# Weighted-value stage of a decoder block's expert mixer: one kind of product for all values, U's low half added on TensorE, and another order of the fetched rows

## The chip, the cores and the metric

The kernel runs on one core of a Trainium2 chip. The metric is the device time of one launch in microseconds (us); lower is better. The kernel before takes 1567.35 us, the median of three runs (1566.92 to 1572.69).

## The reference

A decoder block on 512 tokens of 1024 features: a convolution and an attention branch, then a mixer that retrieves 128 experts for each token out of 16384. The change touches only the mixer's last part.

```python
def chunk(args):
    ht, it, gt = args
    u = eu[it]
    a = jax.nn.gelu(jnp.einsum('ckd,cd->ck', u, ht).astype(jnp.float32), approximate=False) * gt
    return jnp.einsum('ck,ckd->cd', a.astype(ht.dtype), ev[it])
```

Here `it` holds the 128 expert numbers of each token (8 heads, 16 each), `gt` their softmax weights, `eu` and `ev` are tables of 16384 rows of 1024 numbers. All of it is float32.

## The kernel before, in words

The work of the mixer is split by tokens. The first 256 tokens (the dense half) are computed against every expert: for each of the 128 chunks of 128 experts, TensorE forms U times the activations, ScalarE takes the gelu, VectorE multiplies by the gates (zero for experts that a token did not pick), and TensorE adds the product with the V chunk to sums in PSUM. The other 256 tokens (the sparse half, two blocks of 128, t = 0 and 1) get their 128 rows of V by indirect DMA: one fetch brings, for one block, the n-th chosen row of each of 128 tokens (128x1024 numbers, 512 KB), another its 128 coefficients (the gelu values, which an earlier stage spilled to DRAM). VectorE then adds row times coefficient to a sum.

A product of float32 numbers is mostly made of three fp32r products: both operands are split by ScalarE into a rounded high part (`whi`, `phi`) and by VectorE (or GpSimd) into the rest (`wlo`, `plo`), and high x high, low x high and high x low are added.

The stage before this one ends with the U products of the sparse half (lines 1778 to 1780), whose low parts GpSimd makes (L645). The V stage follows; it has 128 steps e = 0 to 127. In each step:

- TensorE: `v_tile(e)`, the products with V chunk e, then `again(e + 2)`, the U products of the dense half two chunks ahead (L1861 and L1863, 16 matmuls). `again` leaves two halves side by side in a PSUM bank: `u_again(e, 0)` and `u_again(e, 1)`, the part that belongs to the activations' low half. `v_tile` has two forms. In even steps (`whole`) both halves of the 1024 columns are three-product sums (`split_products`, lines 1827, 1830, 1833, 12 matmuls). In odd steps the second half of the columns is a plain float32 product of `prod` and `value` (L1843, which stands in the trace as 4 matmul records), and only the first half is split.
- ScalarE: copies U's second half out of PSUM (`ulow`, L960), rounds the U chunk two ahead (L942), gelu of the sum (L968), rounds the product (`phi`, L955), rounds the next V chunk (L949; in odd steps half of it, and copies the other half as it is, L951).
- VectorE: adds the two U halves (`usum`, L1473); adds row block 0 of sparse chunk n into PSUM (L1454, "ps"); product with the gates (`prod`, L1425); low part of U chunk e + 2 (L1432); low part of the product (`plo`, L1468); adds row block 1 into SBUF (L1454, "acc"); low part of the next V chunk (L1463, half as wide ahead of an odd step).
- GpSimd (POOL): nothing but the 512 indirect DMAs, 256 of rows (L687) and 256 of coefficients (L693).
- SyncE issues all other loads.

Which sparse chunk n falls in which step is set by `rows_done(e)`: with BEHIND = 5 and AHEAD = 2 the first is added in step 5 and the last two in step 125, so 7 of the steps between add two. VectorE executes in the written order: where a row is late, everything behind it waits.

GpSimd's order is written out by hand: 8 row fetches (the ring `rows` has 8 buffers, 4 chunks of 2), then 16 coefficient fetches (8 chunks ahead), then a row and a coefficient by turns, and at the end the last 8 rows alone. A row fetch waits for the row 8 before it to be added (`row_added`). VectorE multiplies coefficients by their gates in groups of COEFS = 4 chunks (`scale_coefs`, L1438), ahead of the first of them, and waits there for all 8 fetches of the group.

All fetches wait for `places_ready`, given after VectorE has picked the experts (L1324) and made the lists of row and coefficient numbers (lines 1405 to 1415). After step 1 ScalarE takes the exponentials of the sparse half's scores (`weights_exp(1)`), and after step 3 VectorE normalises them.

```python
def rows_done(e):
    return min(NK, max(0, e - BEHIND) * NK // (NK - BEHIND - AHEAD))
```

Of the kernel before, what the change touches and what calls it, by code (L numbers as in the profile page):

```python
# [22 lines left out]
F32 = mybir.dt.float32  # L23
F32R = mybir.dt.float32r
# [6 lines left out]
P = 128  # L31
# [44 lines left out]
COEFS = 4  # L76
COEF_RING = 8
BEHIND = 5
# [20 lines left out]
def build(nc, x_t, small, w_fg, sub_keys, w_ada, w_front, out_t):  # L99
# [4 lines left out]
    with ExitStack() as ctx:  # L104
# [117 lines left out]
        value = at("value", 22, [P, D - SPLIT], F32)  # L222
        usum = at("usum", 24, [P, 2, HALF], F32)
        ulow = at("ulow", 26, [P, 2, HALF], F32)
# [8 lines left out]
        expert = at("expert", 102, [P, 3, HALF], F32)  # L233
# [31 lines left out]

        def whole(e):

            return e % PAIRED == 0

        def split_width(e):  # L270
            return D if whole(e) else SPLIT

        def halves_left(e):
            return sum(not whole(k) for k in range(e + 1))
# [99 lines left out]
        u_low_taken = sem("u_low_taken")  # L374
        u_first_done = sem("u_first_done")
# [8 lines left out]
        values_ready = sem("values_ready")  # L384
# [7 lines left out]
        token_ready = sem("token_ready")  # L392
        places_ready = sem("places_ready")
# [63 lines left out]
        def _(sp):  # L457
# [21 lines left out]
            def values_load(e, s):  # L479

                if not isinstance(e, int) or e >= RING:
                    if not whole(e - RING):
                        sp.wait_ge(values_ready, halves_left(e - RING))
                    sp.wait_ge(value_lo_ready, e - (RING - 1))
                sp.dma_start(values_in[:, s % RING, :], w_front[C_E + e]).then_inc(values_loaded[s % RING], 16)
# [132 lines left out]
        def _(pool):  # L618
# [63 lines left out]
            def fetch_row(m):  # L682

                n, t, slot = m // PAIR, m % PAIR, m % ROWS
                if m >= ROWS:
                    pool.wait_ge(row_added, m - ROWS + 1)
                g.indirect_dma_start(rows[slot][:, :], None, w_front.rearrange("c p n -> (c p) n"),  # L687
                                     bass.IndirectOffsetOnAxis(row_at[:, t * P + n:t * P + n + 1], 0))\
                 .then_inc(row_in[slot], 16)

            def fetch_coef(m):
                n, t = m // PAIR, m % PAIR
                g.indirect_dma_start(coef[:, t, n:n + 1], None,  # L693
                                     gelu_dram.rearrange("t p g (e o) -> (t p g e) o", o=1),
                                     bass.IndirectOffsetOnAxis(coef_at[:, t * P + n:t * P + n + 1], 0))\
                 .then_inc(coef_in[n // COEFS % COEF_RING], 16)
# [19 lines left out]
        def _(act):  # L716
# [227 lines left out]
            def value_take(e, q, s):  # L944
# [3 lines left out]
                width = split_width(e)  # L948
                a.activation(value_hi[:, s % PAIRED, 0:width], values_in[:, s, 0:width], ACT.Copy).then_inc(value_hi_ready, 1)  # L949
                if not whole(e):  # L950
                    a.activation(value[:, :], values_in[:, s, SPLIT:D], ACT.Copy).then_inc(values_ready, 1)  # L951

            def prod_hi(e, s):
                act.wait_ge(prod_ready, e + 1)
                a.activation(phi[:, s % PAIRED, :], prod[:, s % PAIRED, :], ACT.Copy).then_inc(phi_ready, 1)  # L955

            def v_step(e, q, s, chunk=True, take=True):
# [10 lines left out]
                a.activation(gelu_of(e), usum[:, e % 2, :], ACT.Gelu).then_inc(gelu_done, 1)  # L968
# [8 lines left out]
            group_gelu(NK - 1, NK // RING - 1)  # L977
            value_take(0, 0, 0)
            for e in range(RING):
                v_step(e, 0, e)  # L980
                if e == 1:
                    weights_exp(1)
# [10 lines left out]
        def _(dve):  # L993
# [406 lines left out]
            dve.wait_ge(scat_done, 4 + 2 * GROUPS)  # L1400
            pick_experts(2)
            pick_experts(3, last=True)
            fetched = [picked[:, k, HALF:T] for k in range(3)]
            dve.wait_ge(token_ready, 1)
            v.scalar_tensor_tensor(expert[:, 0, :], fetched[0], float(NK), fetched[1], ALU.mult, ALU.add)
            dve.drain()
            v.tensor_scalar(expert[:, 1, :], expert[:, 0, :], float(C_E * P), None, ALU.add)
            v.tensor_scalar(spill_at[:, :], token[:, :], float(NK * P), None, ALU.mult)
            dve.drain()
            for t in range(PAIR):  # L1410
                some = slice(t * P, (t + 1) * P)
                v.tensor_scalar(expert[:, 2, some], expert[:, 0, some], 1.0, spill_at[:, t:t + 1], ALU.mult, ALU.add)
            dve.drain()
            v.tensor_copy(row_at[:, :], expert[:, 1, :])
            v.tensor_copy(coef_at[:, :], expert[:, 2, :]).then_inc(places_ready, 1)
# [44 lines left out]
            def make_value_lo(e):  # L1460
                dve.wait_ge(value_hi_ready, e + 1)
                width = split_width(e)
                v.tensor_tensor(value_lo[:, e % PAIRED, 0:width], values_in[:, e % RING, 0:width],  # L1463
                                value_hi[:, e % PAIRED, 0:width].bitcast(F32), ALU.subtract).then_inc(value_lo_ready, 1)
# [6 lines left out]
            def add_again(e):  # L1471
# [476 lines left out]
```

## Time and profile before

| what | us |
|---|---|
| median of three runs | 1567.35 |
| the profiled execution, its own time | 1566.16 |
| its span, first to last instruction | 1564.3 |
| PE busy in the span | 1503.9 (96%) |
| DVE busy | 1342.5 (86%) |
| ACT busy | 764.3 (49%) |
| POOL busy | 1065.1 (68%) |

The profiled execution is 1.9 us longer than its span (what lies around the first and the last instruction) and 1.2 us under the median. The V stage runs from about 766 us to 1551 us of the span, half of the kernel. A busy share is an average over stages with different limits, so what bounds this stage is read from its own rows. PE is TensorE, DVE is VectorE, ACT is ScalarE, POOL is GpSimd. In the timeline, a bracket at the end of a row is the idle time ahead of it and what ended that; "issue" means that the engine waited for nothing that the profile shows. A fetch's time on POOL is the making of its transfer, and the data land some microseconds later.

### The profile page before, as it was taken

The page shows a single profiled execution, that of the slowest core. Times are in us where ns is not written, and L with a number is a line of the kernel's source. Part 1 is how long each engine was busy: PE and PEld are TensorE (multiplying, and loading weights), DVE is VectorE, ACT ScalarE, POOL GpSimd, SP SyncE. Part 2 cuts the span into 40 slices and gives each one's busy share as a digit, 9 for nine tenths or more (in the row PEclk, how much of TensorE's full clock was granted, in tenths as well). Part 3 has the DMA queues.
Part 4 walks back from the last instruction along what each step waited for, and adds up shares of the span by engine and source line. Part 5 has one row for each costly group of instructions (what it writes and reads, how often), then busy time and mean ns, then how long its engine had stood idle before and what let it go on. Part 6 is the DMA issues. An engine that isn't in the chain of part 4 may idle for free.

```text
span 1564.3 us, 21531 instructions
## 1 busy us (share of the span) xinstructions
PE 1503.9 (96%) x7040; PEld 1199.9 (77%) x7040; DVE 1342.5 (86%) x2335; ACT 764.3 (49%) x1241; POOL 1065.1 (68%) x732
## 2 busy tenths in 40 slices
PE   7999999999999999999999999899899899898998
PEld 5887778888877888888877777677677677676776
DVE  6497666788998999989789999899898899898998
ACT  4545432433555555554555555454455445454553
POOL 6633223334886777778877788777778777787771
PEclk8999999999999999999999999999999999999999
DMA  9236447222776988989889999999999999999994
GB/s 357 94 98 195 146 160 247 68 82 95 229 246 207 297 279 286 289 287 332 290 307 386 385 358 365 349 365 384 353 386 359 356 363 370 360 377 347 353 388 172
DMA packets 219581, 444.56 MB, mean 284 GB/s; under 512 B 22360, under 2 KB 128984, under 8 KB 219232
## 3 DMA queue, kind: packets, MB, share of 16 engines
q1 hardware_dynamic: 174432, 309.04, 56.9%
q0 software_dynamic: 45056, 134.38, 23.0%
q8 instruction: 46, 0.75, 0.2%
q14 instruction: 47, 0.39, 0.1%
HBM read 407.68 MB, written 35.67 MB: 283 GB/s over the span
## 4 chain that ended last, share of the span: by engine, by line
POOL 38%; issue 31%; PE 13%; DVE 9%; DMA 6%; DVEq 2%; ACT 1%; POOLq 0%; SPq 0%; ACTq 0%
POOL wlo L645 18%; POOL coef L693 10%; POOL rows L687 10%; DMA rows<-w_stream,row_at 5%; PE ps L1861 3%; DVE acc L1454 2%; DVE wlo L1432 2%; DVEq L1444 2%; PE ps L1863 1%; PE ps L1843 1%; PE ps L1613 1%; DVE ps L1454 1%; PE ps L1778 1%; PE ps L1779 1%; PE ps L1780 1%
## 5 line engine op out<-in xcount | busy, mean ns | idle before, releaser
L645 POOL TENSOR_TENSOR wlo<-raw,whi 128x1024 fp32r<-128x1024 f32 x178 | 428.5, 2421 | 295.0 <-ACT whi L724 294.5
L1861 PE MATMUL ps<-acts,whi 128*128 128x512 f32 x1024 | 365.3, 397 | 0.0
L693 POOL DMA_INDIRECT coef<-gelu_spill,coef_at x256 | 305.0, 1192 | 78.0 <-issue 78.0
L687 POOL DMA_INDIRECT rows<-w_stream,row_at x256 | 303.8, 1187 | 79.4 <-issue 73.8
L1863 PE MATMUL ps<-acts,wlo 128*128 128x256 f32 x1024 | 287.0, 280 | 0.0
L724 ACT ACTIVATE whi<-raw 128x1024 fp32r<-128x1024 f32 x176 | 186.2, 1060 | 150.8 <-PE ps L1780 102.9
L1861 PEld LDWEIGHTS ps<-acts,whi 128*128 128x128 f32 x1024 | 192.5, 188 | 46.3
L1778 PE MATMUL ps<-whi,acts 128*128 128x512 f32 x512 | 200.1, 391 | 2.9 <-DVE gate_lo L1347 2.2
L1779 PE MATMUL ps<-wlo,acts 128*128 128x512 f32 x512 | 199.6, 390 | 0.0
L1780 PE MATMUL ps<-whi,acts 128*128 128x512 f32 x512 | 199.2, 389 | 0.0
L1863 PEld LDWEIGHTS ps<-acts,wlo 128*128 128x128 f32 x1024 | 193.1, 189 | 5.0
L1454 DVE SCALAR_TENSOR_TENSOR ps<-rows,coef,ps 128x1024 f32<-128x1024 f32 x126 | 162.3, 1288 | 35.3 <-DMA rows<-w_stream,row_at 26.3
L1454 DVE SCALAR_TENSOR_TENSOR acc<-rows,coef,acc 128x1024 f32<-128x1024 f32 x127 | 162.3, 1278 | 19.4 <-DMA rows<-w_stream,row_at 19.3
L1827 PE MATMUL ps<-whi,phi 128*128 128x512 f32 x384 | 152.0, 478 | 16.9 <-ACT phi L955 16.5
L1432 DVE TENSOR_TENSOR wlo<-raw,whi 128x1024 fp32r<-128x1024 f32 x126 | 153.5, 1218 | 0.0
L1843 PE MATMUL ps<-value,prod 128*128 128x512 f32 x256 | 126.1, 616 | 16.2 <-DVE prod L1425 16.2
L955 ACT ACTIVATE phi<-prod 128x256 fp32r<-128x256 f32 x128 | 53.5, 418 | 177.5 <-DVE prod L1425 177.5
L942 ACT ACTIVATE whi<-raw 128x1024 fp32r<-128x1024 f32 x128 | 134.4, 1050 | 2.9 <-PE ps L1780 2.9
L1463 DVE TENSOR_TENSOR wlo<-values_in,whi 128x1024 fp32r<-128x1024 f32 (+1 forms) x128 | 121.6, 950 | 2.5 <-ACT whi L949 2.3
L1830 PE MATMUL ps<-wlo,phi 128*128 128x512 f32 x384 | 121.9, 399 | 0.0
L1833 PE MATMUL ps<-whi,plo 128*128 128x512 f32 x384 | 121.5, 398 | 0.0
L968 ACT ACTIVATE gout<-usum 128x256 f32<-128x256 f32 x126 | 52.2, 414 | 135.3 <-DVE usum L1473 134.9
(255 smaller groups left out, 2757.3 us busy)
## 6 DMA issues: line engine op xcount, KB each, us to landing
raw<-w_stream SPq DMA_DIRECT2D x304, 512.0 KB, 5.2
values_in<-w_stream SPq DMA_DIRECT2D x128, 512.0 KB, 7.4
ada<-w_ada SPq DMA_DIRECT2D x32, 512.0 KB, 4.1
gelu_spill<-gout SPq DMA_DIRECT2D x64, 256.0 KB, 5.4
gate_spill<-gblock SPq DMA_DIRECT2D x8, 2048.0 KB, 10.3
gates<-gate_spill SPq DMA_DIRECT2D x32, 512.0 KB, 8.9
ada<-w_ada SPq DMA_DIRECT2D x32, 256.0 KB, 7.2
rows<-w_stream,row_at POOLq DMA_INDIRECT x256, 7.1
```

What stands on the lines that cost most here:

```text
L645: g.tensor_tensor(wlo[:, s, :], raw[:, s, :], whi[:, s, :].bitcast(F32), ALU.subtract)\
L687: g.indirect_dma_start(rows[slot][:, :], None, w_front.rearrange("c p n -> (c p) n"), bass.IndirectOffsetOnAxis(row_at[:, t * P + n:t * P ...
L693: g.indirect_dma_start(coef[:, t, n:n + 1], None, gelu_dram.rearrange("t p g (e o) -> (t p g e) o", o=1), bass.IndirectOffsetOnAxis(coef_a ...
L724: a.activation(whi[:, slot, :], raw[:, slot, :], ACT.Copy).then_inc(hi_ready, 1)
L1432: v.tensor_tensor(wlo[:, e % PAIRED, :], raw[:, e % RING, :], whi[:, e % PAIRED, :].bitcast(F32), ALU.subtract).then_inc(u_lo_ready, 1)
L1454: v.scalar_tensor_tensor(total, row, factor, sums[t], ALU.mult, ALU.add).then_inc(row_added, 1)
L1778: mm(out, ahi[:, k, tokens], wh[:, :, n, :], start=k == 0, stop=False)
L1779: mm(out, ahi[:, k, tokens], wl[:, :, n, :], start=False, stop=False)
L1780: last = mm(out, alo[:, k, tokens], wh[:, :, n, :], start=False, stop=k == DK - 1)
L1827: mm(dense_sums(t, half), phi[:, slot, column(t)], vh, start=False, stop=False, skip_group_check=True)
L1861: mm(ps[:, 6 + e % PAIRED, :].rearrange("p (n t) -> p n t", n=2), wh, acts[:, :, k, 0:HALF], start=k == 0, stop=False)
L1863: last = mm(u_again(e, 0), wl, ahi[:, k, 0:HALF], start=False, stop=k == DK - 1)
```

## The change

Four things change in the V stage.

1. TensorE: every step splits both halves of V (`whole` is gone, with the plain float32 product, its operand `value` and the semaphore `values_ready`). ScalarE rounds the whole V chunk in one instruction, and VectorE takes the whole low part.
2. U's second half is no longer added by VectorE. ScalarE's copy `ulow` is now of type fp32r, and TensorE adds it to the first half in PSUM by one product with an identity matrix (`add_low(e + 1)`, between the two halves of `v_tile(e)`). The gelu reads PSUM. ScalarE makes the identity's fp32r copy once.
3. GpSimd's order: the row list is finished first and has its own signal (`rows_placed`); 6 rows, then 8 coefficients (4 chunks), and from then on two rows of chunk n and two coefficients of chunk n + 1 by turns. Coefficients are scaled in groups of 2 chunks. BEHIND is 2, so the first sparse chunk is added in step 2, and the last two still in step 125.
4. The exponentials and the normalising of the sparse half's weights stand ahead of step 0, with a dummy gelu of one element behind the exponentials; the lists of numbers are made by fewer VectorE instructions.

```diff
-COEFS = 4
+COEFS = 2
+FIRST_ROWS = 3
+FIRST_COEFS = 4
 COEF_RING = 8
-BEHIND = 5
+BEHIND = 2
...
-        usum = at("usum", 24, [P, 2, HALF], F32)
-        ulow = at("ulow", 26, [P, 2, HALF], F32)
+        ulow = at("ulow", 24, [P, 2, HALF], F32R)
+        ident_r = at("ident_r", 26, [P, P], F32R)
...
+            def fetch_rows(n):
+
+                for t in range(PAIR):
+                    m = n * PAIR + t
+                    if m >= ROWS:
+                        pool.wait_ge(row_added, m - ROWS + 1)
...
+            pool.wait_ge(rows_placed, 1)
+            for n in range(FIRST_ROWS):
+                fetch_rows(n)
             pool.wait_ge(places_ready, 1)
-            for m in range(ROWS):
-                fetch_row(m)
             for t in range(PAIR):
                 pool.wait_ge(gelu_stored[t], 16 * (NK // RING + 1))
-            ahead = 4 * COEFS
-            for m in range(ahead):
-                fetch_coef(m)
-            for m in range(ROWS, PAIR * NK):
-                fetch_row(m)
-                k = m - ROWS + ahead
-                if k < PAIR * NK:
-                    fetch_coef(k)
+            for n in range(FIRST_COEFS):
+                fetch_coefs(n)
+            for n in range(FIRST_ROWS, NK):
+                fetch_rows(n)
+                if n + FIRST_COEFS - FIRST_ROWS < NK:
+                    fetch_coefs(n + FIRST_COEFS - FIRST_ROWS)
...
+            a.activation(ident_r[:, :], ident[:, :], ACT.Copy).then_inc(ident_ready, 1)
...
-                a.activation(gelu_of(e), usum[:, e % 2, :], ACT.Gelu).then_inc(gelu_done, 1)
+                a.activation(gelu_of(e), u_again(e, 0), ACT.Gelu).then_inc(gelu_done, 1)
...
+            weights_exp(1)
+            a.activation(root_scratch[:, :], eps[:, :], ACT.Gelu)
             value_take(0, 0, 0)
...
+            v.tensor_scalar(row_at[:, :], expert[:, 0, :], float(C_E * P), None, ALU.add).then_inc(rows_placed, 1)
...
-            def add_again(e):
-                dve.wait_ge(u_low_taken, e + 1)
-                v.tensor_tensor(usum[:, e % 2, :], u_again(e, 0), ulow[:, e % 2, :], ALU.add).then_inc(u_added, 1)
...
+            def add_low(e):
+                pe.wait_ge(u_low_taken, e + 1)
+                mm(u_again(e, 0), ident_r[:, :], ulow[:, e % 2, :], start=False, stop=True,
+                   skip_group_check=True).then_inc(u_added, 1)
+
             def v_tile(e, s, final=False):
-                if whole(e):
-                    split_products(e, 1, final)
+                last = split_products(e, 1, final)
+                if final:
+                    last.then_inc(dense_done, 1)
                 else:
-                    pe.wait_ge(prod_ready, e + 1)
-                    pe.wait_ge(values_ready, halves_left(e))
...
+                    add_low(e + 1)
                 split_products(e, 0, final).then_inc(dense_done if final else values_used, 1)
```

Two places show how instructions move. On POOL, the beginning of the fetches (the end of the first 8 rows, the coefficients behind them, and the first of the turns), before:

```order
L687 DMA rows_154<-w_stream,row_at 128x1024
L687 DMA rows_155<-w_stream,row_at 128x1024
L693 DMA coef<-gelu_spill,coef_at 128x1 [waits gelu_stored1,gelu_stored0]
L693 DMA coef<-gelu_spill,coef_at 128x1 x15
L687 DMA rows_148<-w_stream,row_at 128x1024 [waits row_added]
L693 DMA coef<-gelu_spill,coef_at 128x1
L687 DMA rows_149<-w_stream,row_at 128x1024 [waits row_added]
```

And now, in the same place:

```order
L684 DMA coef<-gelu_spill,coef_at 128x1 [waits gelu_stored1,gelu_stored0,places_ready]
L684 DMA coef<-gelu_spill,coef_at 128x1 x7
L678 DMA rows_153<-w_stream,row_at 128x1024
L678 DMA rows_154<-w_stream,row_at 128x1024
L684 DMA coef<-gelu_spill,coef_at 128x1 x2
L678 DMA rows_147<-w_stream,row_at 128x1024 [waits row_added]
```

The number of fetches is the same, 512; the coefficients run 1 chunk ahead of the rows where they ran 4 ahead of them.

On DVE, one step in the middle of the stage, before (the step ends with the full low part of V, the next one with half of it):

```order
L1473 TENSOR_TENSOR usum<-ps,ulow 128x256 [waits u_low_taken]
L1438 TENSOR_TENSOR coef<-coef,gate_of 128x2x4 [waits coef_in3]
L1454 SCALAR_TENSOR_TENSOR ps<-rows_148,coef,ps 128x1024 [waits row_in0]
L1425 TENSOR_TENSOR prod<-gout,gates 128x256 [waits values_used,gelu_done]
L1432 TENSOR_TENSOR wlo<-raw,whi 128x1024 [waits hi_ready]
L1468 TENSOR_TENSOR plo<-prod,phi 128x256 [waits phi_ready]
L1454 SCALAR_TENSOR_TENSOR acc<-rows_149,coef,acc 128x1024 [waits row_in1]
L1463 TENSOR_TENSOR wlo<-values_in,whi 128x1024 [waits value_hi_ready]
```

And now:

```order
L1424 TENSOR_TENSOR coef<-coef,gate_of 128x2x2 [waits coef_in6]
L1440 SCALAR_TENSOR_TENSOR ps<-rows_147,coef,ps 128x1024 [waits row_in0]
L1411 TENSOR_TENSOR prod<-gout,gates 128x256 [waits values_used,gelu_done]
L1418 TENSOR_TENSOR wlo<-raw,whi 128x1024 [waits hi_ready]
L1453 TENSOR_TENSOR plo<-prod,phi 128x256 [waits phi_ready]
L1440 SCALAR_TENSOR_TENSOR acc<-rows_148,coef,acc 128x1024 [waits row_in1]
L1448 TENSOR_TENSOR wlo<-values_in,whi 128x1024 [waits value_hi_ready]
```

The `usum` instruction is gone, the low part of V is full in every step, and the scaling comes in every second chunk with half the columns.

## Rows read from the trace of the kernel before

**Rows 1.** POOL, waits from 700 us on: for what, us in total, times, longest.

```profile
POOL rows L687 <- DVE ps L1454: 4.0, 13, 0.3
```

**Rows 2.** DVE, waits from 780 us on, the two longest in total.

```profile
DVE ps L1454 <- DMA rows<-w_stream,row_at: 26.3, 24, 2.7
DVE acc L1454 <- DMA rows<-w_stream,row_at: 19.3, 14, 4.1
```

**Rows 3.** Timeline of POOL, first and 505th fetch: start us, us, what, idle before.

```profile
766.39 1.13 POOL L687 DMA_INDIRECT rows<-w_stream,row_at  x1 [1.65 <-DVE coef_at L1415]
...
1519.46 1.23 POOL L687 DMA_INDIRECT rows<-w_stream,row_at  x1 [0.30 <-issue]
```

**Rows 4.** Busy time in two stretches: us, PE, PEld, DVE, ACT, POOL, clock, DMA share, GB/s.

```profile
850.00:900.00 50.00, 50.00 (x239) 39.53 (x238) 48.51 (x64) 26.25 (x48) 39.78 (x34) 1.00 1.00 383
1400.00:1500.00 100.00, 92.80 (x420) 71.25 (x419) 88.22 (x114) 47.32 (x85) 79.50 (x67) 0.95 0.96 359
```

**Rows 5.** Timeline of PE, two steps: products with V and the first matmul behind them.

```profile
1201.79 1.88 PE L1843 MATMUL ps<-value,prod 128*128 128x512 f32 x4
...
1204.89 0.39 PE L1861 MATMUL ps<-acts,whi 128*128 128x512 f32 x1
...
1207.70 0.64 PE L1827 MATMUL ps<-whi,phi 128*128 128x512 f32 x2
...
1210.48 0.39 PE L1861 MATMUL ps<-acts,whi 128*128 128x512 f32 x1
```

**Rows 6.** Page's costliest groups: busy us, mean ns | idle before, releaser.

```profile
L693 POOL DMA_INDIRECT coef<-gelu_spill,coef_at x256 | 305.0, 1192 | 78.0 <-issue 78.0
...
L1863 PE MATMUL ps<-acts,wlo 128*128 128x256 f32 x1024 | 287.0, 280 | 0.0
...
L1863 PEld LDWEIGHTS ps<-acts,wlo 128*128 128x128 f32 x1024 | 193.1, 189 | 5.0
```

**Rows 7.** Timeline of POOL, three fetches in a row.

```profile
862.75 1.50 POOL L687 DMA_INDIRECT rows<-w_stream,row_at  x1 [0.31 <-issue]
864.56 1.23 POOL L693 DMA_INDIRECT coef<-gelu_spill,coef_at  x1 [0.30 <-issue]
866.09 0.94 POOL L687 DMA_INDIRECT rows<-w_stream,row_at  x1 [0.30 <-issue]
```

**Rows 8.** Timeline of DVE at the same time.

```profile
862.22 1.22 DVE L1432 TENSOR_TENSOR wlo<-raw,whi 128x1024 fp32r<-128x1024 f32 x1
863.36 0.42 DVE L1468 TENSOR_TENSOR plo<-prod,phi 128x256 fp32r<-128x256 f32 x1
863.69 1.28 DVE L1454 SCALAR_TENSOR_TENSOR acc<-rows,coef,acc 128x1024 f32<-128x1024 f32 x1
864.89 0.68 DVE L1463 TENSOR_TENSOR wlo<-values_in,whi 128x512 fp32r<-128x512 f32 x1
865.76 0.43 DVE L1473 TENSOR_TENSOR usum<-ps,ulow 128x256 f32<-128x256 f32 x1 [0.20 <-ACT ulow L960]
...
866.52 1.29 DVE L1454 SCALAR_TENSOR_TENSOR ps<-rows,coef,ps 128x1024 f32<-128x1024 f32 x1
```

**Rows 9.** Timeline of DVE, the last rows: starts of three steps.

```profile
1527.42 1.29 DVE L1454 SCALAR_TENSOR_TENSOR ps<-rows,coef,ps 128x1024 f32<-128x1024 f32 x1 [0.52 <-DMA rows<-w_stream,row_at]
...
1533.26 1.29 DVE L1454 SCALAR_TENSOR_TENSOR ps<-rows,coef,ps 128x1024 f32<-128x1024 f32 x1
...
1538.57 1.29 DVE L1454 SCALAR_TENSOR_TENSOR ps<-rows,coef,ps 128x1024 f32<-128x1024 f32 x1
```

**Rows 10.** Timeline of DVE, ahead of the first fetch: the row numbers' first instruction.

```profile
762.46 2.43 DVE L1407 TENSOR_SCALAR expert<-expert 128x256 f32<-128x256 f32 x1
```

**Rows 11.** Timeline of PE (first product with V) and of ACT (a table load).

```profile
772.93 0.70 PE L1827 MATMUL ps<-whi,phi 128*128 128x512 f32 x2
...
777.30 1.28 ACT L908 ACT_TABLE_LOAD   x1
```

**Rows 12.** The coefficient fetches from 900 to 1500 us, issue to landing.

```profile
DMA to landing us min/median/max: 4.0/6.0/7.8
```

More of the change, by code:

```diff
@@ L263, in ada_tile @@
             return ada1[:, q * DK // 2 + k // 2, k % 2 * 2 * QW:(k % 2 + 1) * 2 * QW]
[L266 to L274, printed above, removed]
         sums = [ps[:, 4:6, :].rearrange("p b n -> p (b n)"), acc[:, 1, :]]
@@ L698, in _, with fetch_coefs @@
+            def fetch_coefs(n):
+                for t in range(PAIR):
+                    g.indirect_dma_start(coef[:, t, n:n + 1], None,
+                                         gelu_dram.rearrange("t p g (e o) -> (t p g e) o", o=1),
+                                         bass.IndirectOffsetOnAxis(coef_at[:, t * P + n:t * P + n + 1], 0))\
+                     .then_inc(coef_in[n // COEFS % COEF_RING], 16)
             for e in range(POOL_LO):
                 lo_part(C_E + e, e)
+            pool.wait_ge(rows_placed, 1)
@@ L947, in value_take @@
                     act.wait_ge(values_used, e - (PAIRED - 1))
[L948 to L951, printed above, removed]
+                a.activation(value_hi[:, s % PAIRED, :], values_in[:, s, :], ACT.Copy).then_inc(value_hi_ready, 1)
             def prod_hi(e, s):
@@ L1461, in make_value_lo @@
                 dve.wait_ge(value_hi_ready, e + 1)
-                width = split_width(e)
-                v.tensor_tensor(value_lo[:, e % PAIRED, 0:width], values_in[:, e % RING, 0:width],
-                                value_hi[:, e % PAIRED, 0:width].bitcast(F32), ALU.subtract).then_inc(value_lo_ready, 1)
+                v.tensor_tensor(value_lo[:, e % PAIRED, :], values_in[:, e % RING, :],
+                                value_hi[:, e % PAIRED, :].bitcast(F32), ALU.subtract).then_inc(value_lo_ready, 1)
             def prod_lo(e):
@@ L1484, in _ @@
                 prod_lo(e)
-                if e == 3:
-                    weights_normed(1)
-                    dve.drain()
-                    v.tensor_copy(gate_of[:, :, :].rearrange("p t n -> p (t n)"), fetched[2])
-                    dve.drain()
                 for n, t in due[1:]:
@@ L1834, in split_products @@
                 return last
+            def add_low(e):
+                pe.wait_ge(u_low_taken, e + 1)
+                mm(u_again(e, 0), ident_r[:, :], ulow[:, e % 2, :], start=False, stop=True,
+                   skip_group_check=True).then_inc(u_added, 1)
             def v_tile(e, s, final=False):
[L1837 to L1846 removed]
+                last = split_products(e, 1, final)
+                if final:
+                    last.then_inc(dense_done, 1)
+                else:
+                    add_low(e + 1)
                 split_products(e, 0, final).then_inc(dense_done if final else values_used, 1)
             def again(e, s):
[L1851 to L1854 removed]
+                pe.wait_ge(gelu_done, NK + 1 + e)
                 if not isinstance(e, int) or e >= POOL_LO:
@@ L1871, in _ @@
                 again(e, e)
+            pe.wait_ge(ident_ready, 1)
+            add_low(0)
             for e in range(NK - PAIRED):
```

53 lines of the change are left out of this document (14 added, 39 removed).

## The prediction

> **What bounds the kernel now.** I read the waits first. From 700 us on POOL waits for almost nothing: 4.0 us in all for VectorE to free a row buffer [rows 1], and 0.3 us of issue ahead of each fetch, which no engine causes (78.0 us for 256) [rows 6]. VectorE waits 45.6 us in 38 pieces for rows to land [rows 2]. So in the V stage the engine that others wait for is POOL, though it is the one that computes nothing: it makes 512 fetches back to back from 766.39 us on. The first 504 take 1519.46 - 766.39 = 753.1 us [rows 3], **1.494 us each**, so a chunk (2 rows, 2 coefficients) costs 5.98 us.
>
> Then the stretches [rows 4]: from 850 to 900 us PE has no gap, since POOL began ahead and the 8 row buffers still hold what it fetched; from 1400 to 1500 PE is busy 92.8 of 100. TensorE's own pace: an odd V product takes 1204.89 - 1201.79 = 3.10 us, `again` 1207.70 - 1204.89 = 2.81, an even V product 1210.48 - 1207.70 = 2.78 [rows 5], so two steps take 11.50 and one 5.75 us. That is 0.23 us faster than POOL's chunk. DMA moves 383 GB/s in the first stretch and 359 in the second [rows 4], so in the second it is below what it can do.
>
> **Why a fetch takes 1.49 us** decides the case. A fetch is 0.94 us on its own plus 0.30 of issue, but the mean is 1.192 busy [rows 6]. Lay POOL's timeline over VectorE's [rows 7, 8]. The fetch of 862.75 begins while VectorE forms a low part (both inputs in SBUF), which hands over at 863.36; 0.90 later, at 864.25, the fetch ends. That of 864.56 begins within the row addition into `acc` (SBUF again), which hands over at 864.89, and takes 1.23. That of 866.09 begins beside `usum`, which reads PSUM, and takes 0.94. So a fetch that begins during a VectorE instruction with two SBUF inputs waits until that ends; then it needs 0.90. The mean wait is 1.192 - 0.945 = 0.247 us.
>
> The Trainium skill (SBUF — State Buffer, Who interferes with whom) says that a VectorE instruction with two SBUF inputs holds the port that GpSimd reads through, as an exclusive lock, and the trace agrees; the same list infers that `tensor_tensor` does not hold up descriptor generation, and the trace shows 0.56 us of hold-up behind one [rows 7]. By that inference the fetches would not feel the change on VectorE, and the sum below would be without its third term, 6.6 us faster than before.
>
> **The change part by part.**
>
> *V as three products, identity product.* Each step becomes 2.81 + 2.78 plus the added matmul. The trace has none alone. Low bound: the 256-column matmul in `again` costs what is left of an 8th of 2.81 (0.35), about 0.12. High bound: no overlap at all, 0.28 of its own and 0.19 of weight load, 0.47 [rows 6]. Nearest is the first, same shape and type: 5.71 a step, against 5.75. With PE off the path, I count **0**. With the high bound 6.06 a step, 128 of them from 775 end at 1551, where the stage ends now, so even that fits.
>
> *ScalarE* loses one of two instructions for odd chunks, and waits for `add_low` before the gelu. That stands 1.4 us into `v_tile(e)`, and the gelu's product is wanted 4.3 us later: **0**. *VectorE* loses `usum` (0.42 a step) and gains 1.14 - 0.60 = 0.54 in every second (0.60 is the half width's 0.68 less the 0.08 by which such an instruction overlaps the next; 1.14 is as long as a full U part takes, 863.36 - 862.22) [rows 8]: its steps were 5.84 and 5.31 [rows 9] and become 5.42 each, plus about 0.13 a chunk of scaling. It stays under 5.98: **0** directly.
>
> *Start.* The row list is ready where the first of several instructions ended, at 762.46 + 2.43 = 764.89 [rows 10]. With the 0.30 that lay between the last list and the first fetch, POOL begins at 765.2 instead of 766.4: **-1.2 us**. Six row fetches take about 8 us, and the spilled gelus, needed then, land some 5 us after 767; at worst the wait eats the 1.2. The exponentials moved ahead of step 0 cost ScalarE two table loads of 1.28 [rows 11] ahead of the first V chunk's rounding, of which a little is hidden: the first V product goes from 772.9 to about 775.3. What hides it is TensorE's slack: 128 steps of 5.71 from 775.3 end at 1506. Without that cover it would cost the 2.4. The first row addition is in step 2, near 787; the fetch that waits for it is the 19th, at 765.2 + 18 x 1.4 = 790: no stall, with 3 us to spare.
>
> *Order of fetches.* Before, the last fetch that VectorE waits for is the 505th (row block 0 of chunk 124) [rows 3]; its step 123 starts at 1527.42 and step 125 at 1538.57 [rows 9]. From there to the span's end are 1564.3 - 1538.6 = 25.7 us. Now chunks 126 and 127 are scaled as a group, and the group is complete with the 510th fetch, the last coefficient: 509 fetches after the first, plus 6.0 to land [rows 12] and 0.3. At an unchanged 1.494 that is 765.2 + 760.5 + 6.3 = 1532.0, 6.6 us earlier than 1538.6 (the start is in it). The reason: coefficients fetched far ahead no longer push back the rows, and VectorE is less behind at the end.
>
> *Price of a fetch.* Time in which VectorE holds POOL off, per two steps: before, 2 x (0.34 + 1.13 + 0.34 + 1.20) + 1.14 + 0.60 = 7.76 us (durations from start to start) [rows 8]; now 8.30, 7% more, while `usum`, free for POOL, is gone. Bounds: nothing (fetches fall beside free instructions as now), or as the square of each instruction's length (a fetch at a random moment waits half of what it meets), 12% more, 15 us. I take it proportional, between them: 0.247 x 0.07 = 0.017 us a fetch, x 509 = **+8.7 us**.
>
> Sum: -6.6 + 8.7 = +2.1 us against the profiled execution's 1566.16 us: 1568.3, and since that execution lies 1.2 under the median, the median would be 1569.5. I put **1568 us**, no change that can be told (0.5%, 7.8 us, is about what a measurement of this kernel can tell).
>
> **Rivals.**
>
> *Fetches fall into step with VectorE (faster).* The pattern of 1.50, 1.23, 0.94 [rows 7] and one more of 0.95 takes, with four times 0.30, 5.82 us, just a VectorE step of 5.84: the two lock together. Now every step is alike (5.42 of work, stretched to PE's 5.71), where before 5.84 and 5.31 took turns. If four fetches fit each step, a fetch costs 1.43, and 509 end at 765.2 + 727.9 + 6.3 = 1499; the stage then ends with TensorE, about 1506 + 14 = 1520 and the time is near 1525. A partial hold, at 1.47 for each, gives 1568 - 0.04 x 509 = 1548. For it: regular steps. Against it: the scaling in every second chunk, and the wait there, which break the rhythm. It decides below 1.492.
>
> *Fetches fall in the wrong place (slower).* The longest wait, a fetch that begins just as the full low part of V begins, costs 1.13; there is now such an instruction in every step, not in every second, and the group's wait for its last coefficient sets VectorE to start right behind a fetch each time. If one fetch more per two chunks (of 8) meets it, at 2.03 instead of 1.23, each fetch is 0.1 dearer: +50 us, 1618; if it is so in a third of the stage, 1585. It decides above 1.522. For it: 8.30 of 11.96 us held. Against: today the mean wait is 0.247 us, well under what such meetings give, so the two engines mostly find their gaps.
>
> *Nothing moves* because the bound is the memory system: 359 to 383 GB/s, DMA share 0.96 to 1.00 [rows 4]. The bytes are the same, so the time is 1566 to 1568. Against it: the loads of raw and values are never waited for.
>
> **Numbers.** Forecast and "nothing moves", within 0.5%: 0.48. In step, by more than 0.5%: 0.28, most of it partial. Wrong place: 0.24. The range goes from 1549 (the partial hold) to 1584 (the third of the stage); bounds of the fetch's price alone give 1560 to 1575.
>
> **What the profile after would show.** POOL gapless from 765 to some 1540, mean fetch near 1.21 us busy; VectorE's waits moved from the row additions to the scaling (L1424), on coefficients, in every second chunk; PE steps of 5.71 where nothing waits and its waits grown to about 50 us; the first V product near 775. I am wrong if POOL shows gaps, if PE has none, or if the mean fetch is under 1.17 or over 1.24.

## The result

The changed kernel takes 1522.26 us, the median of 8 runs (1518.29 to 1526.91), beside 1567.14 for the kernel before: a ratio of 0.9716, with a 95% interval of 0.9696 to 0.9736. It is 45 us faster. The time lies below the range of the forecast (1549 to 1584), and next to the rival "fetches fall into step with VectorE", which gave 1525.

### The profile page after: what moved, and what is told of

Read it like the earlier page. It is cut to its first block, busy times and chain, and to the rows that moved or that the text cites. A ratio compares the mean times of both kernels' runs of the same rounds, so it can differ in the third digit from the quotient of the medians.

```text
span 1518.7 us, 21852 instructions
## 1 busy us (share of the span) xinstructions
PE 1485.2 (98%) x7296; PEld 1235.7 (81%) x7296; DVE 1334.5 (88%) x2237; ACT 767.9 (51%) x1179; POOL 1024.4 (67%) x732
## 4 chain that ended last, share of the span: by engine, by line
PE 59%; POOL 28%; issue 8%; DVE 2%; DMA 1%; ACT 1%; DVEq 0%; SPq 0%; ACTq 0%; POOLq 0%
POOL coef L684 15%; POOL rows L678 13%; PE ps L1756 8%; PE ps L1757 8%; PE ps L1758 8%; PE ps L1505 5%; PE ps L1507 5%; PE ps L1506 5%; PE ps L1836 4%; PE ps L1805 2%; PE ps L1808 2%; PE ps L1811 2%; PE ps L1770 2%; PE ps L1838 2%; PE ps L1639 1%
## 5 line engine op out<-in xcount | busy, mean ns | idle before, releaser
L678 POOL DMA_INDIRECT rows<-w_stream,row_at x256 | 265.1, 1036 | 77.9 <-issue 77.9
L1805 PE MATMUL ps<-whi,phi 128*128 128x512 f32 x512 | 164.1, 402 | 7.0 <-ACT phi L942 7.0
L1448 DVE TENSOR_TENSOR wlo<-values_in,whi 128x1024 fp32r<-128x1024 f32 x128 | 155.8, 1217 | 6.9 <-ACT whi L938 6.8
L1808 PE MATMUL ps<-wlo,phi 128*128 128x512 f32 x512 | 161.6, 397 | 0.0
L1811 PE MATMUL ps<-whi,plo 128*128 128x512 f32 x512 | 159.6, 393 | 0.0
L938 ACT ACTIVATE whi<-values_in 128x1024 fp32r<-128x1024 f32 x128 | 134.5, 1051 | 4.6 <-PE ps L1811 2.2
L949 ACT ACTIVATE ulow<-ps 128x256 fp32r<-128x256 f32 x128 | 49.0, 383 | 139.8 <-PE ps L1838 139.6
```

The source lines that it names most:

```text
L678: g.indirect_dma_start(rows[m % ROWS][:, :], None, w_front.rearrange("c p n -> (c p) n"), bass.IndirectOffsetOnAxis(row_at[:, t * P + n:t ...
L1805: mm(dense_sums(t, half), phi[:, slot, column(t)], vh, start=False, stop=False, skip_group_check=True)
L1808: mm(dense_sums(t, half), phi[:, slot, column(t)], vl, start=False, stop=False, skip_group_check=True)
L1811: last = mm(dense_sums(t, half), plo[:, slot, column(t)], vh, start=False, stop=final, skip_group_check=True)
```

## The profile after

The profiled execution took 1520.55 us with a span of 1518.7. From the page of the changed kernel, its busy line and its two groups of fetches (busy us, mean ns, idle before and its releaser):

```profile
PE 1485.2 (98%) x7296; PEld 1235.7 (81%) x7296; DVE 1334.5 (88%) x2237; ACT 767.9 (51%) x1179; POOL 1024.4 (67%) x732
...
L684 POOL DMA_INDIRECT coef<-gelu_spill,coef_at x256 | 302.9, 1183 | 79.6 <-issue 77.9
L678 POOL DMA_INDIRECT rows<-w_stream,row_at x256 | 265.1, 1036 | 77.9 <-issue 77.9
```

Before, a coefficient took 1.192 us [rows 6] and a row about as much:

```profile
L687 POOL DMA_INDIRECT rows<-w_stream,row_at x256 | 303.8, 1187 | 79.4 <-issue 73.8
```

Now a row fetch takes 1.036 and a coefficient 1.183, 1.110 on the mean, and with the 0.30 of issue about 1.41 us a fetch, where it was 1.494 from start to start. POOL is still never idle for another engine in the V stage. What has gone is the waiting behind it. The waits of VectorE from 780 us on (us in total, times, longest):

```profile
DVE coef L1424 <- DMA coef<-gelu_spill,coef_at: 10.5, 4, 4.8
DVE prod L1411 <- ACT gout L957: 2.5, 1, 2.5
```

45.6 us of waiting for rows [rows 2] became 10.5 us of waiting for coefficients, in 4 pieces, the longest before the first addition. The windows of the changed kernel (columns as in rows 4) show TensorE without a gap in two stretches, in the later of which it was busy 92.8 of 100 us before [rows 4], and DMA at 393 to 399 GB/s:

```profile
850.00:900.00 50.00, 50.00 (x256) 42.18 (x255) 48.45 (x59) 26.51 (x44) 39.25 (x36) 1.00 1.02 399
1400.00:1480.00 80.00, 80.00 (x407) 67.43 (x406) 77.66 (x91) 44.73 (x71) 62.88 (x57) 1.00 1.01 393
```

It isn't without gaps everywhere. Behind two of the steps in which VectorE adds two chunks (the extra additions begin at 1133.87 and 1314.81 us), the next coefficients come late, TensorE idles up to 2.0 us, and its step takes 9.52 and 9.58 us instead of 5.7. The first of them:

```profile
1135.00:1145.00 10.00, 8.01 (x35) 6.43 (x34) 7.67 (x10) 3.87 (x7) 7.87 (x8) 0.88 0.93 335
```

The granted clock is 0.88 there and 1.00 in the 10 us before. The kernel before shows more of this, its longest stretch here:

```profile
1430.00:1455.00 25.00, 18.09 (x75) 13.43 (x74) 19.12 (x25) 8.03 (x15) 20.12 (x17) 0.80 0.90 316
```

No run separates what the clock costs from the wait that comes ahead of its fall.

**How the fetches fall now.** The timelines of POOL and of VectorE in the changed kernel, one step (start us, us, what):

```profile
1207.01 1.22 POOL L684 DMA_INDIRECT coef<-gelu_spill,coef_at  x1 [0.31 <-issue]
1208.53 0.94 POOL L678 DMA_INDIRECT rows<-w_stream,row_at  x1 [0.30 <-issue]
1209.78 0.94 POOL L678 DMA_INDIRECT rows<-w_stream,row_at  x1 [0.30 <-issue]
1211.03 1.42 POOL L684 DMA_INDIRECT coef<-gelu_spill,coef_at  x1 [0.30 <-issue]
1212.75 1.22 POOL L684 DMA_INDIRECT coef<-gelu_spill,coef_at  x1 [0.31 <-issue]
```

```profile
1206.12 1.28 DVE L1440 SCALAR_TENSOR_TENSOR acc<-rows,coef,acc 128x1024 f32<-128x1024 f32 x1
1207.32 1.22 DVE L1448 TENSOR_TENSOR wlo<-values_in,whi 128x1024 fp32r<-128x1024 f32 x1
1208.63 0.16 DVE L1424 TENSOR_TENSOR coef<-coef,gate_of 128x4 f32<-128x4 f32 x1
1208.87 1.29 DVE L1440 SCALAR_TENSOR_TENSOR ps<-rows,coef,ps 128x1024 f32<-128x1024 f32 x1
1210.07 0.42 DVE L1411 TENSOR_TENSOR prod<-gout,gates 128x256 f32<-128x256 f32 x1
1210.40 1.22 DVE L1418 TENSOR_TENSOR wlo<-raw,whi 128x1024 fp32r<-128x1024 f32 x1
1211.54 0.42 DVE L1453 TENSOR_TENSOR plo<-prod,phi 128x256 fp32r<-128x256 f32 x1
1211.87 1.27 DVE L1440 SCALAR_TENSOR_TENSOR acc<-rows,coef,acc 128x1024 f32<-128x1024 f32 x1
1213.07 1.22 DVE L1448 TENSOR_TENSOR wlo<-values_in,whi 128x1024 fp32r<-128x1024 f32 x1
```

The fetch of 1207.01 begins within the addition into `acc`, gets its turn at 1207.32, when the low part of V starts, and ends 0.91 later; with 0.30 of issue the next starts at 1208.53, 1.21 us after the low part did. The full low part is 1.13 long (from start to hand-over), so it has been over for 0.08 us, and the fetch takes 0.94. So does the second, since the addition into PSUM holds nothing off. The third meets the low part of U, the fourth the next addition into `acc`, and from there it repeats. Four fetches fit a step exactly, and two of them are not held off at all. This goes on through the stage: of the 476 stretches of 8 fetches from the 25th fetch on (each begins one fetch later than the last), 309 take 11.25 to 11.27 us, VectorE's two steps of 5.51 and 5.75, and 66 take 11.43 or 11.44, TensorE's two of 5.70 and 5.73.

**How they fell before.** The same two timelines in the kernel before, in a stretch that the forecast did not look at:

```profile
1387.44 1.23 POOL L687 DMA_INDIRECT rows<-w_stream,row_at  x1 [0.30 <-issue]
1388.97 0.94 POOL L693 DMA_INDIRECT coef<-gelu_spill,coef_at  x1 [0.30 <-issue]
1390.22 1.10 POOL L687 DMA_INDIRECT rows<-w_stream,row_at  x1 [0.30 <-DVE ps L1454]
1391.62 1.17 POOL L693 DMA_INDIRECT coef<-gelu_spill,coef_at  x1 [0.30 <-issue]
1393.09 2.02 POOL L687 DMA_INDIRECT rows<-w_stream,row_at  x1 [0.30 <-issue]
```

```profile
1387.77 0.68 DVE L1463 TENSOR_TENSOR wlo<-values_in,whi 128x512 fp32r<-128x512 f32 x1
1388.37 0.41 DVE L1473 TENSOR_TENSOR usum<-ps,ulow 128x256 f32<-128x256 f32 x1
1388.88 1.29 DVE L1454 SCALAR_TENSOR_TENSOR ps<-rows,coef,ps 128x1024 f32<-128x1024 f32 x1
1390.08 0.42 DVE L1425 TENSOR_TENSOR prod<-gout,gates 128x256 f32<-128x256 f32 x1
1390.41 1.22 DVE L1432 TENSOR_TENSOR wlo<-raw,whi 128x1024 fp32r<-128x1024 f32 x1
1391.55 0.42 DVE L1468 TENSOR_TENSOR plo<-prod,phi 128x256 fp32r<-128x256 f32 x1
...
1393.08 1.22 DVE L1463 TENSOR_TENSOR wlo<-values_in,whi 128x1024 fp32r<-128x1024 f32 x1
```

Here the low part is the half one, over after 0.60 us. The next fetch still comes 1.20 after its start, so 0.60 of the free time is gone; the second fetch (1390.22) no longer fits and meets `prod`, the third begins behind the low part of U, and the fourth starts at 1393.09, 0.01 us after a full low part has begun, and waits all of it: 2.02 us. Fetches of more than 1.8 us: 34 of the 488 from the 25th on before, 1 of 488 now. Over all 488, what the fetches took beyond 0.945 us each was 121 us before and is 78 now. Of the 43 us between, 25 come from fetches that began under the full low part of V (26.4 us of it before, 1.1 now), 11 from those under `prod` and `plo` (11.4 and 0.4), and 10 from those under the low part of U (53.7 and 43.5); the additions into `acc` take 5 more.

## The experiments

After the result the theory, called S in the expectations, was: the length of VectorE's instructions between two fetches decides whether POOL keeps step; the order of the fetches matters little, and the load of TensorE or VectorE is not what the 45 us are. The rivals: O, the new order of fetches puts them in the gaps; L, the load (of VectorE above all) is the bound.

**One part of the change each.** First the new order of fetches alone, on the kernel before (the exponentials and the normalising move ahead by one and two steps with it):

```diff
-COEFS = 4
+COEFS = 2
+FIRST_ROWS = 3
+FIRST_COEFS = 4
-BEHIND = 5
+BEHIND = 2
...
+            for n in range(FIRST_ROWS, NK):
+                fetch_rows(n)
+                if n + FIRST_COEFS - FIRST_ROWS < NK:
+                    fetch_coefs(n + FIRST_COEFS - FIRST_ROWS)
```

> The kernel before with only the new order of fetches (two rows, two coefficients by turns, coefficients one chunk ahead, scaled in groups of 2, first addition in step 2; the weights are normalised after step 1 instead of 3). Theory S (the length of VectorE's step decides: four fetches fit a step of 5.5 us or more in gaps of its SBUF work; before, steps of 5.84 and 5.31 us alternate and the short one throws POOL out of step): the steps still alternate, so only a small gain, about 1550 to 1560 us, mean fetch still 1.17 us busy or more. Theory O (the order puts the fetches in the gaps): most of the gain, 1520 to 1530 us.

Measured: 1556.94 us, ratio 0.9944 (0.9928 to 0.9961). The mean fetch is (1.225 + 1.138) / 2 = 1.18 us busy. VectorE's only wait of size moved to the scaling, as forecast:

```profile
DVE coef L1439 <- DMA coef<-gelu_spill,coef_at: 38.1, 32, 4.0
```

Then the other way round, the changed kernel with the old order, groups of 4 and BEHIND = 5:

```diff
-COEFS = 2
-FIRST_ROWS = 3
-FIRST_COEFS = 4
+COEFS = 4
 COEF_RING = 8
-BEHIND = 2
+BEHIND = 5
...
-            for n in range(FIRST_ROWS, NK):
-                fetch_rows(n)
...
+            for m in range(ROWS, PAIR * NK):
+                fetch_row(m)
+                k = m - ROWS + ahead
+                if k < PAIR * NK:
+                    fetch_coef(k)
```

> The changed kernel with the old order of fetches, scaling in groups of 4 and first addition in step 5. Theory S: VectorE's steps are even (5.51 us), so four fetches fit each and nearly all of the gain stays, 1518 to 1530 us. Theory O: the gain is gone, 1560 to 1570 us.

Measured: 1524.73 us, ratio 0.9735 (0.9716 to 0.9754), mean fetch 1.10 us. Rival O falls: with the old order nearly all of the gain stays.

The changed kernel with `usum` on VectorE again:

```diff
+            def add_again(e):
+                dve.wait_ge(u_low_taken, e + 1)
+                v.tensor_tensor(usum[:, e % 2, :], u_again(e, 0), ulow[:, e % 2, :], ALU.add).then_inc(u_added, 1)
...
-                    add_low(e + 1)
...
-            add_low(0)
```

> The changed kernel with U's second half added by VectorE again (no identity product). VectorE's step becomes about 5.85 to 5.95 us, each step. Theory S: VectorE is now the bound, 128 steps of 5.9 plus scaling, so about 1555 to 1570 us, POOL still in step with it (or waiting). Theory O: 1525 to 1535 us, since VectorE's own load would not matter.

Measured: 1559.07 us, ratio 0.9957 (0.9944 to 0.9970). Its two groups of fetches, and what VectorE waits for:

```profile
L685 POOL DMA_INDIRECT coef<-gelu_spill,coef_at x256 | 325.7, 1272 | 79.7 <-issue 77.9
L679 POOL DMA_INDIRECT rows<-w_stream,row_at x256 | 279.7, 1092 | 78.0 <-issue 77.1
...
DVE coef L1425 <- DMA coef<-gelu_spill,coef_at: 6.8, 7, 2.1
```

VectorE hardly waits, so POOL keeps up, but VectorE's steps are now 5.84 us, 6.09 with the scaling, and the stage goes at that pace. The mean fetch is 1.18 us here, all but what it was before the change, and 388 of the 476 stretches of 8 fetches take 11.92 to 11.94 us, VectorE's two steps together. So where the two are in step, the price of a fetch is not POOL's own but a quarter of VectorE's step, here and in the changed kernel.

The identity product alone, on the kernel before, with the odd halves still plain float32:

```diff
-            def add_again(e):
-                dve.wait_ge(u_low_taken, e + 1)
-                v.tensor_tensor(usum[:, e % 2, :], u_again(e, 0), ulow[:, e % 2, :], ALU.add).then_inc(u_added, 1)
...
+            def add_low(e):
+                pe.wait_ge(u_low_taken, e + 1)
+                mm(u_again(e, 0), ident_r[:, :], ulow[:, e % 2, :], start=False, stop=True,
+                   skip_group_check=True).then_inc(u_added, 1)
```

> The kernel before with only the identity product: usum gone, odd V halves still a plain float32 product, so VectorE's steps are 5.4 and 4.9 us by turns. Theory S: less work on VectorE, but the short steps leave no room for four fetches; POOL stays the bound with a mean fetch near 1.17 busy, 1545 to 1560 us. Theory L (VectorE's total work is what bounds, less of it is faster): 1525 us or less.

Measured: 1553.03 us, ratio 0.9926 (0.9898 to 0.9955). VectorE has 0.42 us less to do in each step and still waits for rows (block 0, and 8.6 us ahead of block 1), and now for the gelu too; the mean fetch is 1.16 us:

```profile
DVE ps L1457 <- DMA rows<-w_stream,row_at: 43.2, 40, 3.2
DVE prod L1428 <- ACT gout L971: 32.3, 48, 3.8
```

This run alone says less than the others: its TensorE has the identity product on top of the plain float32 one, so its steps are longer than in either kernel (see the run with both changes below).

**More work on VectorE.** On the kernel before, V's low part in full width in every step (and ScalarE's rounding, from which it is taken); in odd steps half of it is used by nobody:

```diff
-                width = split_width(e)
-                v.tensor_tensor(value_lo[:, e % PAIRED, 0:width], values_in[:, e % RING, 0:width],
-                                value_hi[:, e % PAIRED, 0:width].bitcast(F32), ALU.subtract).then_inc(value_lo_ready, 1)
+                v.tensor_tensor(value_lo[:, e % PAIRED, :], values_in[:, e % RING, :],
+                                value_hi[:, e % PAIRED, :].bitcast(F32), ALU.subtract).then_inc(value_lo_ready, 1)
```

> The kernel before with the full width of V rounded on ScalarE and the full low part formed on VectorE in every step, used or not (odd halves still multiplied as plain float32): 64 times 0.54 us more on VectorE, nothing less. Theory S: VectorE's steps are even at 5.84 us, so the fetches keep step: 1550 to 1562 us, faster than before although more is done. Theory L: slower, by up to 34 us, 1575 to 1600.

Measured: 1555.28 us, ratio 0.9922 (0.9894 to 0.9951). 35 us of useless work on the second busiest engine make the kernel 12 us faster. VectorE's waits for rows shrink from 45.6 us to 6.8:

```profile
DVE acc L1453 <- DMA rows<-w_stream,row_at: 3.5, 3, 1.4
DVE ps L1453 <- DMA rows<-w_stream,row_at: 3.3, 6, 0.9
```

**Less work on VectorE.** The changed kernel with a narrower low part, in two widths:

```diff
+                width = D - 128 if e >= 2 else D
-                v.tensor_tensor(value_lo[:, e % PAIRED, :], values_in[:, e % RING, :],
-                                value_hi[:, e % PAIRED, :].bitcast(F32), ALU.subtract).then_inc(value_lo_ready, 1)
+                v.tensor_tensor(value_lo[:, e % PAIRED, 0:width], values_in[:, e % RING, 0:width],
+                                value_hi[:, e % PAIRED, 0:width].bitcast(F32), ALU.subtract).then_inc(value_lo_ready, 1)
```

> The changed kernel with VectorE's low part of V only 896 of 1024 columns wide from step 2 on (left out: the low parts of the last 128 columns, which stay stale): 0.13 us less work on VectorE in each step, 128 steps. Theory S (a fetch released at the start of the low part ends 0.90 us later and the next starts 0.30 after that, at 1.20, so the low part has to be over by then, and only then do two fetches fit the free time behind it, 1.37 us long): the low part now ends 0.2 us before that, the second fetch falls into prod, and the next ones end up at the start of the low part and wait a whole one, so POOL costs more per fetch: 1545 to 1570 us, slower by 25 us or more although less is computed. Theory L (VectorE's and TensorE's loads bound the changed kernel): no slower, 1505 to 1523 us.

> The same with 992 of 1024 columns (the low parts of the last 32 columns left out): 0.03 us less work in each step. Theory S: the next fetch starts 0.10 us into the free time of 1.37 us, the second at 1.35, still in it, so nothing is lost: 1515 to 1524 us. Theory L: the same within 2 us, 1515 to 1523. Only the pair with 896 columns tells them apart: a cliff between the two widths speaks for S.

Measured: with 896 columns 1568.75 us, ratio 1.0012 (0.9991 to 1.0032), all of the gain gone; with 992 columns 1521.49, ratio 0.9708 (0.9680 to 0.9735), all of it there. The edit between the two is 96 columns, 0.10 us in a step. In the kernel with 896 columns, POOL and then VectorE:

```profile
1209.81 1.16 POOL L678 DMA_INDIRECT rows<-w_stream,row_at  x1 [0.31 <-issue]
1211.28 1.91 POOL L684 DMA_INDIRECT coef<-gelu_spill,coef_at  x1 [0.30 <-issue]
```

```profile
1210.07 1.28 DVE L1440 SCALAR_TENSOR_TENSOR acc<-rows,coef,acc 128x1024 f32<-128x1024 f32 x1
1211.27 1.09 DVE L1449 TENSOR_TENSOR wlo<-values_in,whi 128x896 fp32r<-128x896 f32 x1
```

The fetch of 1211.28 starts 0.01 us after the low part and waits all of it. The kernel with 992 columns shows how near the edge lies, POOL and then VectorE again:

```profile
1204.98 0.94 POOL L678 DMA_INDIRECT rows<-w_stream,row_at  x1 [0.30 <-issue]
```

```profile
1205.00 0.44 DVE L1411 TENSOR_TENSOR prod<-gout,gates 128x256 f32<-128x256 f32 x1
```

The second free fetch starts 0.02 us ahead of `prod`, in time.

The changed kernel with the half low part in odd chunks, as wide as it was before the change:

```diff
+                width = D if e % 2 == 0 or e < 2 else SPLIT
```

> The changed kernel with the low part of V only 512 of 1024 columns wide in every odd chunk (left out: the low parts of those chunks' second half), as wide as VectorE did it before the change, while TensorE still makes all its products: 64 times 0.54 us less on VectorE. Theory S: in every second step the low part is over 0.6 us before the next fetch starts, the fetches lose step, 1530 to 1550 us, slower than the changed kernel by 8 us or more though less is computed. Theory L: no slower than the changed kernel, 1510 to 1523 us.

Measured: 1545.40 us, ratio 0.9843 (0.9806 to 0.9879): 23 us slower than the changed kernel, though VectorE does 35 us less. Rival L falls with these runs: less work was slower, and useless work faster. VectorE's load is the bound only where its step is longer than the 5.7 us that TensorE needs, as in the run with `usum` put back.

**POOL out of the way.** The kernel before without coefficient fetches from chunk 16 on:

```diff
-                if k < PAIR * NK:
+                if k < PAIR * 16:
                     fetch_coef(k)
...
-                dve.wait_ge(coef_in[b % COEF_RING], 16 * PAIR * COEFS * (b // COEF_RING + 1))
+                if b < 4:
+                    dve.wait_ge(coef_in[b % COEF_RING], 16 * PAIR * COEFS * (b // COEF_RING + 1))
...
+            v.memset(coef[:, :, 16:], 1.0)
```

> The kernel before without the coefficient fetches from chunk 16 on (left out: those coefficients are set to 1, and the scaling doesn't wait for them), so POOL has 224 of its 512 fetches less, while VectorE, ScalarE and TensorE have the same work. If POOL's fetches are what the kernel before loses against the changed one: the stage goes at TensorE's 5.75 us a step, 1515 to 1525 us, VectorE waiting for no row. If VectorE's own work costs it: still above 1545.

Measured: 1518.96 us, ratio 0.9697 (0.9667 to 0.9726). With POOL idle between fetches, VectorE waits for no row, and the stage goes at TensorE's pace:

```profile
1400.00:1480.00 80.00, 79.89 (x374) 62.25 (x373) 78.06 (x103) 43.68 (x78) 45.90 (x29) 1.00 1.02 397
```

So making the fetches at POOL's pace, and what came of it, cost the kernel before 48 us. The changed kernel comes within about 3 us of this run with all its fetches. Its TensorE step is a little shorter, 5.71 us on the mean where this one has 5.75, so the two don't divide the same 48 us exactly.

**Both changes of VectorE's step, nothing else.** The identity product and the full low part on the kernel before (the edits of the fourth and the fifth experiment together):

> The kernel before with the two changes of VectorE's step and nothing else: the identity product instead of usum, and the full low part of V in every step (used or not); the odd halves of V stay plain float32 products, order of fetches and all else as before. Theory S: POOL keeps step, most of the gain is there. TensorE's step is then 5.71 and, in odd steps, 3.10 + 0.12 + 2.81 = 6.03 us, mean 5.87, so 128 of them are 20 us more than at 5.71: 1525 to 1542 us. If the three-product form matters by itself for POOL: above 1550.

Measured: 1535.89 us, ratio 0.9795 (0.9767 to 0.9823). Its TensorE, at the starts of an odd V product, of the next even one and of the next odd one:

```profile
1199.93 1.88 PE L1844 MATMUL ps<-value,prod 128*128 128x512 f32 x4
...
1205.97 0.64 PE L1823 MATMUL ps<-whi,phi 128*128 128x512 f32 x2
...
1211.71 1.88 PE L1844 MATMUL ps<-value,prod 128*128 128x512 f32 x4
```

6.04 and 5.74 us, mean 5.89. From the first to the last product with V TensorE idles 3.0 us in all, so it is the bound here, which is why the three-product form, at 5.71 on the mean, is worth something in the changed kernel.

**Two attempts at more.** Groups of 4 chunks in the changed kernel, to save every second scaling:

```diff
-COEFS = 2
+COEFS = 4
 FIRST_ROWS = 3
-FIRST_COEFS = 4
+FIRST_COEFS = 7
```

> The changed kernel with coefficients scaled in groups of 4 chunks instead of 2 and fetched 4 chunks ahead of their rows (7 chunks first instead of 4): every third and fourth step loses 0.24 us of scaling on VectorE, so its steps are 5.51, 5.51, 5.51 and 5.75. Theory S: still in step (5.51 is enough), and what is left to win is small, since TensorE needs 5.70 a step: 1516 to 1523 us. If VectorE alone is the bound now: 7 us less, about 1515.

Measured: 1528.45 us, ratio 0.9754 (0.9732 to 0.9776), 6 us slower than the changed kernel, and above the 1516 to 1523 that I expected. VectorE waits 18.3 us for rows in 26 pieces; that more coefficients are fetched ahead of the rows would explain it, but no run tests that. And the first addition one step later:

```diff
-BEHIND = 2
+BEHIND = 3
```

> The changed kernel with the first row addition in step 3 instead of 2 (BEHIND = 3): VectorE doesn't wait 4.8 us for the first coefficients, but one step more adds two rows. Theory S: within 4 us of the changed kernel, 1517 to 1526 us, since TensorE's 5.70 us a step is all but the bound. If the wait at the start sets the end: up to 4.8 us less, 1517.

Measured: 1521.04 us, ratio 0.9699 (0.9670 to 0.9728), the same as the changed kernel. No version tried is clearly better than it.

## Why the prediction was wrong, point by point

*What bounds the kernel before: right.* POOL's fetches did, and the run without most coefficient fetches puts their cost at 48 us.

*Why a fetch takes 1.49 us: right.* A fetch that begins during an instruction of VectorE with two SBUF inputs waits for its end and then takes 0.90 us. Laid over the 488 fetches of the kernel before from the 25th on, with each overlap of neighbouring instructions taken off, this gives every duration within 0.1 us but for 3 of them, and all 488 in the changed kernel. The mean wait of 0.247 us was taken from the coefficients alone; with the rows it is 0.245.

*"Price of a fetch": the step that failed.* I took the waiting as proportional to the time that VectorE holds POOL off, 7% more, +0.017 us a fetch, +8.7 us in all. Measured: 1.110 us busy instead of 1.190, **-0.080 us a fetch**, x 509 = -41 us. The sign was wrong, not only the size. Neither bound, nothing and 12% more, allowed a fetch to get cheaper. The estimate took the fetches as falling anywhere, but they don't: one that was held off is followed by the next 1.2 us after the instruction that held it has handed over. So not the sum of the held time counts but what stands on VectorE 1.2 us later, and a longer instruction there (1.13 instead of 0.60) is the better one. The pattern of 5.82 us that the text quotes for the rival showed this; I treated steps of equal length as a rival at 0.28 instead of walking the fetches through the new step. The sign that the prediction had set itself, a mean fetch under 1.17 us, was met.

*A detail that hid it.* I gave VectorE's new step 5.42 us. It is 5.51 without scaling and 5.75 with it (without scaling the next addition starts 1.31 us after the low part began; taking 0.42 for `usum` off the old step had left 1.22). At 5.42 the second free fetch would meet `prod`; the kernel with 896 columns, whose steps are 5.38, shows what that does.

*The rival and its point of decision: right.* It was to decide below 1.492 us a fetch, with 1.43 in full step and a time near 1525. Measured: (1483.92 - 762.29) / 509 = 1.418 and 1522. Its counter-argument, that the scaling in every second chunk breaks the rhythm, fell: the scaling lies in the free time of the step.

*Order of fetches, -6.6 us with the start.* Alone it gives 10 us, and in the changed kernel undoing it with BEHIND costs 2.5, with intervals that overlap. As a separate gain it is small there: the last fetch that VectorE waits for starts at 1483.92 us, and the stage then ends with TensorE.

*Nothing for TensorE: right in size of the step, wrong in its weight.* 5.70 and 5.73 us by turns, as the 5.71 said. But with POOL out of the way, TensorE's pace is the bound, and the plain float32 form would cost some 11 us (1535.89 against 1524.73, which also differ in the start of the stage). The steps alone, 5.89 against 5.71, would make that 23 us; no run shows where the rest stays. TensorE's waits, expected to grow to about 50 us, are 5.2 from 780 us on.

*ScalarE and the start.* The first V product came at 772.2, not at 775.3, mostly because the stage before ended at 763.8 instead of 766.6 in that execution. That part is luck of the one execution: over the runs that keep this part of the changed kernel as it is, that end lies between 763.1 and 768.6. The wait for the spilled gelus took 1.7 us of POOL, a little more than the 1.2 allowed. The first addition waited 4.8 us for its coefficients, which I had missed; moving it (BEHIND = 3) took that wait away, but VectorE's waits for coefficients still come to 10 us, and the time is the same.

*The inference of the Trainium skill* (SBUF — State Buffer, Who interferes with whom) that `tensor_tensor` does not hold up descriptor generation would have made the time 6.6 us less than before. The runs contradict it: with 896 columns the fetch that begins 0.01 us behind a `tensor_tensor` of two SBUF inputs takes 1.91 us instead of 0.94, and that kernel is 47 us slower than the one with 992.

## What to carry to other kernels

Where one engine holds another off, don't multiply mean waits: write both engines' instructions of one step under each other, walk the released one through two periods, and see whether the pattern closes and by how much it misses the next obstacle. Here it closed with 0.08 us to spare behind the low part and, with 992 columns, 0.02 ahead of `prod`. A pattern that closes ties the two engines together, as the run with `usum` put back shows: the released engine then takes the other's pace. A kernel tuned to such a fit should be measured again after any small edit of the holding engine's step, also one that only takes work away.

## What the runs showed of the hardware

- A fetch by indirect DMA on POOL takes 0.94 us, plus 0.30 between two. If it begins while VectorE runs an instruction with two SBUF inputs (`tensor_tensor`, or `scalar_tensor_tensor` into SBUF), it ends 0.90 us after that instruction has handed over: up to 2.03 us in the kernel before. If it begins beside one that reads PSUM, nothing is added (118 fetches under the addition into PSUM, 0.95 on the mean), and what VectorE starts while the fetch is under way doesn't lengthen it (1204.98 above, `prod` 0.02 us behind it).
- Because of that, less work can take more time: 0.10 us less in each of VectorE's steps (896 columns instead of 992) made the kernel 47 us slower, and 35 us of useless work made another 12 us faster.
- DMA moved 399 GB/s in the changed kernel where it had moved 359 to 383: what looked like a saturated share (0.96 to 1.00) was not the limit.
